# Chunks of every second 128-row block change places in the images of a block inverse, in a two-layer RWKV/RetNet/attention trunk

## The chip, the cores and the metric

The kernel runs on one NeuronCore of a Trainium2 chip. The metric is the device time of the whole program in microseconds (us). TensorE multiplies matrices into eight PSUM banks, VectorE (DVE) and ScalarE (ACT) read them out, GpSimd (POOL) splits weights, SyncE (SP) issues the DMAs. TensorE is a 128x128 array; a product whose operands have 64 rows and 64 columns occupies one of four 64x64 tiles of it. Which one follows from the partitions: the row half is where both operands lie, the column half is where the output lies.

## The reference, cut to what matters

Two layers. Each projects h = rmsnorm(x) (512 x 1024) to 4160 columns for four head groups, and sends their joined, gated outputs through one output projection. The change touches the RWKV-7 group alone (4 heads of 64):

```
def step(state, inp):
    r_t, w_t, k_t, v_t, kk_t, a_t = inp
    s_kk = jnp.einsum('bhij,bhj->bhi', state, kk_t)
    state = (state * w_t[:, :, None, :]
             - s_kk[..., None] * (kk_t * a_t)[:, :, None, :]
             + v_t[..., None] * k_t[:, :, None, :])
    y_t = jnp.einsum('bhij,bhj->bhi', state, r_t)
    return state, y_t
state0 = jnp.zeros((B, H, N, N), jnp.float32)
_, y = lax.scan(step, state0, xs)
```

The kernel computes this recurrence in chunks of 64 positions. Within a chunk the steps form a unit triangular 64x64 system per head, whose inverse T is needed; with it come W and U, and from those the chunk's transition and its output.

## The kernel before

Positions are 512 = 4 blocks t of 128 rows, each of two chunks c of 64. With 4 heads there are 16 matrices "m" = (t, h), each holding two chunks: chunk 0 on partitions 0 to 63, chunk 1 on 64 to 127. So every 64x64 product of one chunk has its operands on row half c.

STEPS (layer_steps) is one list that all engines follow. Most of it is projections: per tile of 128 output columns eight slices, each three products of 512 columns (L663 to L665: high x high, low x high, high x low). In the part that matters here a projection is cut into quarters (two slices, six products), and `mid[i]` and `after[i]` place the small steps between the quarters, where ScalarE and VectorE have time to evict what TensorE made. `mid[i]` stands inside job i//2 of the list mq0, mq1, mk0, mk1, mv0, mv1, moba_g0, ...

The steps that the change touches, in order:

- `factors` (DVE): alpha (L1423) and rho (L1425), the operands AR, one multiplication of 128x1024 each; the transposed alpha rows go to BA.
- `scores` (PE, L775 and L776): per block 8 products of 64x64 on 128 columns, masked into SC by DVE (L1447); SC holds 16 matrices by (t, h).
- SyncE sends the A part of SC through memory, DVE inverts 16x16 diagonal blocks (`block_rows`, last L1464), SyncE writes them to t_scratch and tt_scratch (L441, eight small stores) and reads back whole images Ti and TiT (`inverses_back`, L441, two loads of 512 KB). The next weight load (L459) is issued behind them. GpSimd splits a weight tile into high and low (L588, L595).
- `chunk_b` (PE L864, eviction ACT L1210): SC times V, one bank at mid[2], one at mid[3].
- `inverse_x`, `inverse_y`, `inverse_yt` (PE, all by each_matrix, L808; evictions ACT L1174, DVE L1470 and L1477) for level 16, then x and yt for level 32, at mid[4] to mid[8]: 32 products a visit. The first waits for the loads of the images.
- `chunk_uw` (PE L877, eviction ACT L1216) at mid[10]: four bank jobs in banks 7, 5, 6, 7. ScalarE has the retention's square roots (`ret_root`, L1260) ahead of these evictions.
- `chunk_gh`, `chunk_q`, `chunk_y1` (PE, by_chunk, L909 to L917): the row half is chunk c, the column half is head hh, bank c. These loops go round all four tiles.

`begin` makes TensorE wait until the bank of a job has been read; `end` signals that it is full. The table bank_jobs gives each job its bank.

## Time and profile before

| | us |
|---|---|
| median of 3 runs (648.99 to 649.96) | 649.53 |
| the profiled execution | 649.84 |
| its span | 647.9 |
| TensorE busy in it | 623.8 (96%) |
| VectorE, ScalarE, GpSimd busy | 359.5, 255.0, 250.4 |

TensorE's granted clock is 0.99 of full speed over the span. Busy time of TensorE is the union of its matmuls' modelled durations, so what a loop costs is better read from the start of its first product to the start of the first product behind it. One f32 product leaves two MATMUL records, so a count of records is twice that of products; a projection's product leaves one. The table of the costliest groups gives for each line the busy time, the mean duration of one record, and the idle time ahead.

### The profile page before, as it was taken

Reading aid. Unit: us, or ns where it says so; the run is one execution under the profiler, and the core shown is the slowest. Engines: PE = TensorE matmul, PEld = TensorE weight load, DVE = VectorE, ACT = ScalarE, POOL = GpSimd, SP = SyncE. Lnnn points to the kernel's source line nnn. Section 1 sums busy time; section 2 is a strip of 40 time slices with the busy share of each in tenths; the row PEclk is TensorE's granted clock in tenths of the full one; section 3 lists DMA queues with packets and bytes.
Section 4 is the critical chain, followed back from the end, with each engine's and each line's share of the span. In section 5 each row is a group of like instructions: output and inputs, shape, how many; then the busy total and the mean of one; then the engine's idle time right before and its main releaser. Section 6 shows DMA issues by size and latency. Waiting matters only on the chain.

```text
span 647.9 us, 11976 instructions
## 1 busy us (share of the span) xinstructions
PE 623.8 (96%) x4939; PEld 495.9 (77%) x4939; DVE 359.5 (55%) x615; ACT 255.0 (39%) x491; POOL 250.4 (39%) x192
## 2 busy tenths in 40 slices
PE   4999999999999999999999999999999999999994
PEld 3777878888877776878877787888787777687884
DVE  4838965441148557783262896645123765688433
ACT  4463422432135436443345442242213535534421
POOL 3663644315513123446515353431461313154620
PEclk9999999999999999999989999999999999999997
DMA  8775633327222121355543233241822122125503
GB/s 245 225 243 148 159 98 87 85 51 166 70 62 67 34 66 32 97 147 159 168 113 98 65 98 98 67 107 17 180 82 67 34 67 56 43 65 179 147 0 129
DMA packets 122615, 66.76 MB, mean 103 GB/s; under 512 B 31359, under 2 KB 115907, under 8 KB 122435
## 3 DMA queue, kind: packets, MB, share of 16 engines
q1 hardware_dynamic: 122562, 66.02, 37.8%
q8 instruction: 39, 0.64, 0.4%
q14 instruction: 14, 0.11, 0.0%
HBM read 55.78 MB, written 10.22 MB: 102 GB/s over the span
## 4 chain that ended last, share of the span: by engine, by line
PE 90%; DVE 3%; ACT 2%; DMA 2%; issue 1%; SPq 0%; DVEq 0%; ACTq 0%
PE bank L663 24%; PE bank L664 22%; PE bank L665 22%; PE bank L808 3%; PE bank L761 2%; PE bank L822 2%; PE bank L849 2%; DMA pages<-in_x_dram 2%; PE bank L833 1%; PE bank L775 1%; DVE act_lo L1339 1%; PE bank L933 1%; PE bank L968 1%; PE bank L864 1%; PE bank L984 1%
## 5 line engine op out<-in xcount | busy, mean ns | idle before, releaser
L595 POOL TENSOR_TENSOR w_lo<-w_raw,w_hi 128x512 fp32r<-128x512 f32 x164 | 226.3, 1403 | 314.2 <-ACT w_hi L1062 314.2
L663 PE MATMUL bank<-act_hi,w_hi 128*128 128x512 f32 x656 | 267.2, 407 | 1.8 <-DVE act_lo L1665 1.3
L665 PE MATMUL bank<-act_lo,w_hi 128*128 128x512 f32 x656 | 256.1, 390 | 0.0
L664 PE MATMUL bank<-act_hi,w_lo 128*128 128x512 f32 x656 | 256.1, 390 | 0.0
L663 PEld LDWEIGHTS bank<-act_hi,w_hi 128*128 128x128 f32 x656 | 123.1, 188 | 40.7 <-issue 14.5
L665 PEld LDWEIGHTS bank<-act_lo,w_hi 128*128 128x128 f32 x656 | 123.1, 188 | 26.6
L664 PEld LDWEIGHTS bank<-act_hi,w_lo 128*128 128x128 f32 x656 | 123.4, 188 | 23.9 <-issue 1.4
L1062 ACT ACTIVATE w_hi<-w_raw 128x512 fp32r<-128x512 f32 x142 | 81.3, 622 | 51.4 <-PE bank L665 47.4
L1151 ACT ACTIVATE pages<-bank 128x512 f32<-128x512 f32 x24 | 14.4, 598 | 111.6 <-PE bank L665 111.6
L588 POOL TENSOR_TENSOR w_hi<-w_raw,constants 128x512 fp32r<-128x512 f32 x22 | 23.4, 1085 | 58.0 <-DMA w_raw<-in_w_in_dram 46.2
L1676 DVE TENSOR_TENSOR x_or_y<-x_or_y,bank 128x512 f32<-128x512 f32 x16 | 11.0, 688 | 37.6 <-PE bank L665 37.6
L1184 ACT ACTIVATE pages<-pages,small 128x128 f32<-128x128 f32 (+3 forms) x32 | 17.8, 558 | 18.2 <-DVE small L1508 18.2
L1383 DVE SCALAR_TENSOR_TENSOR pages<-bank,params,pages 128x511 f32<-128x511 f32 (+1 forms) x14 | 10.4, 743 | 25.8 <-ACT pages L1098 25.8
L1134 ACT ACTIVATE x_or_y<-bank 128x512 f32<-128x512 f32 x16 | 9.6, 598 | 36.3 <-PE bank L665 36.3
L1503 DVE SCALAR_TENSOR_TENSOR pages<-bank,bias 128x128 f32<-128x128 f32 (+3 forms) x32 | 14.8, 484 | 15.5 <-PE bank L822 15.5
L1098 ACT ACTIVATE pages<-bank,params_derived 128x512 f32<-128x512 f32 (+1 forms) x14 | 9.6, 687 | 32.9 <-PE bank L665 32.3
L808 PEld LDWEIGHTS bank<-pages 64*64 64x64 f32 x640 | 19.4, 135 | 3.6 <-issue 3.6
L808 PE MATMUL bank<-pages 64*64 64x64 f32 x640 | 20.8, 220 | 0.0
L1477 DVE COPY_PREDICATED pages<-level_mask,bank 128x512 f32<-128x512 uint8 x8 | 6.0, 745 | 23.8 <-PE bank L808 23.8
L1673 DVE TENSOR_TENSOR pages<-pages 128x512 f32<-128x512 f32 x12 | 10.9, 912 | 13.7 <-ACT pages L1069 13.6
L1638 DVE RECIPROCAL pages<-pages 128x256 f32<-128x256 f32 x8 | 13.7, 1734 | 8.4 <-ACT pages L1260 8.4
L1440 DVE SCALAR_TENSOR_TENSOR x_or_y<-x_or_y,bank 128x512 f32<-128x512 f32 x16 | 10.9, 684 | 13.2 <-ACT x_or_y L1134 13.2
(178 smaller groups left out, 726.9 us busy)
## 6 DMA issues: line engine op xcount, KB each, us to landing
w_raw<-in_w_in_dram SPq DMA_DIRECT2D x66, 512.0 KB, 4.1
w_raw<-in_w_out_dram SPq DMA_DIRECT2D x16, 512.0 KB, 3.9
x_scratch<-x_or_y SPq DMA_DIRECT2D x16, 256.0 KB, 4.6
x_or_y<-x_scratch SPq DMA_DIRECT2D x16, 256.0 KB, 2.7
pages<-in_x_dram SPq DMA_DIRECT2D x4, 512.0 KB, 8.9
out_dram<-pages SPq DMA_DIRECT2D x4, 512.0 KB, 4.0
bias_scratch<-pages SPq DMA_DIRECT2D x1, 1280.0 KB, 7.4
constants<-in_consts_dram SPq DMA_DIRECT2D x1, 1064.5 KB, 6.5
```

Source lines behind the costliest of these rows:

```text
L588: pool.tensor_tensor(w_hi[:, i % HI, k, :], raw, const("one").unsqueeze(2).to_broadcast([P, H, P]), ALU.mult).then_inc(s("w_high_pool"), 1)
L595: ins = pool.tensor_tensor(w_lo[:, i % LO, k, :], w_raw[:, i % RAW, k, :], w_hi[:, i % HI, k, :].bitcast(F32), ALU.subtract)
L663: mm(b[:, :], hi, act_hi[:, k, :], start=n == 0, stop=False)
L664: mm(b[:, :], lo, act_hi[:, k, :], start=False, stop=False)
L665: ins = mm(b[:, :], hi, act_lo[:, k, :], start=False, stop=n == KT - 1)
L761: ins = pe.transpose(b[:, t * P:(t + 1) * P], src[:, p, t * P:(t + 1) * P], ident)
L808: ins = mm(b[r, i * CH:(i + 1) * CH], lhs[r, 8 * g + i, :], rhs[r, 8 * g + i, :], start=True, stop=True)
L1062: go(w_hi[:, i % HI, k, :], w_raw[:, i % RAW, k, :], ACT.Copy).then_inc(s("w_high"), 1)
L1151: go(dst, ps(job, layer)[:, :], ACT.Copy).then_inc(done(job, layer), 1)
L1184: go(pb, pb, ACT.Exp, bias=row_max[:, n:n + 1], accum_out=row_sum[:, n:n + 1]).then_inc(s("prob"), 1)
L1503: ins = stt(PB[:, hh, c0:c0 + w], ps(job, layer)[:, c0:c0 + w], 0.125, bias[:, 2 * p + hh, T - w:T], ALU.mult, ALU.add)
L1638: mark(dve.reciprocal(v, v))
```

## The change

The two chunks of an odd block t swap partitions in what is laid out by their own positions: AR holds their columns in swapped places (chunk_place), so the alpha rows and BA do too. The images Ti, TiT and Xm become two halves s of eight matrices j, where a half holds one chunk of even blocks and the other of odd ones. SC keeps its partitions but orders its matrices with even blocks first (slot). All loops on images run over IMAGE: (j, odd, c). The two chunk_b steps become one at mid[3]. Bank of uw3: 4 in place of 7. The images are read back by eight loads of 128 KB, alpha and rho are written by three multiplications each, and chunk_q adds to swapped places.

```diff
+def chunk_place(c):
+    return c ^ 1 if c // 2 % 2 else c
+def slot(t, h):
+    return (t % 2 * (NT // 2) + t // 2) * HEADS + h
+IMAGE = [(j, odd, c) for j in range(2 * HEADS) for odd in range(2) for c in range(2)]
...
-    for i, step in [(2, ("chunk_b", 0)), (3, ("chunk_b", 1)), (INV0, ("inverse_x", 16)), ...
+    for i, step in [(3, ("chunk_b",)), (INV0, ("inverse_x", 16)), ...
...
-            layer += [(f"uw{t}", (7, 5, 6, 7)[t], 1) for t in range(NT)]
+            layer += [(f"uw{t}", (7, 5, 6, 4)[t], 1) for t in range(NT)]
...
-                load(Ti, t_scratch.rearrange("m q y -> q m y"), "t_back")
-                load(TiT, tt_scratch.rearrange("m q y -> q m y"), "t_back")
+                for image in range(2):
+                    for r in range(2):
+                        slots = lambda v, c: v.rearrange("(o j) (c q) y -> q c o j y", o=2, c=2)[:, c, image ^ r]
+                        load(Ti[head_rows(r), image], slots(t_scratch, r), "t_back")
+                        load(TiT[head_rows(r), image], slots(tt_scratch, image), "t_back")
...
-                        each_matrix(f"x{n}_{g}", SC[:, :, 128:192], Ti, g)
+                    banks = [begin(f"x{n}_{g}", layer) for g in range(2)]
+                    for j, odd, c in IMAGE:
+                        r, o = head_rows(c), head_rows(c ^ odd)
+                        ins = mm(banks[c][o, j * CH:(j + 1) * CH], SC[r, 2 * HEADS * odd + j, 128:192], Ti[r, c ^ odd, j, :], start=True, stop=True)
...
-                        each_matrix(f"y{n}_{g}", TiT, Xm, g)
+                        r, o = head_rows(c ^ odd), head_rows(c)
+                        ins = mm(banks[c ^ odd][o, j * CH:(j + 1) * CH], TiT[r, c, j, :], Xm[r, c, j, :], start=True, stop=True)
...
-                        each_matrix(f"yt{n}_{g}", Xm, TiT, g)
+                        r = head_rows(c ^ odd)
+                        ins = mm(banks[c][r, j * CH:(j + 1) * CH], Xm[r, c, j, :], TiT[r, c, j, :], start=True, stop=True)
...
-                def each_matrix(job, lhs, rhs, g):
-                    b = begin(job, layer)
-                    for i in range(8):
-                        for c in range(2):
-                            r = slice(64 * c, 64 * c + 64)
-                            ins = mm(b[r, i * CH:(i + 1) * CH], lhs[r, 8 * g + i, :], rhs[r, 8 * g + i, :], start=True, stop=True)
-                    end(ins, job, layer)
...
+                def chunk_b():
+                    banks = [begin(f"b{odd}", layer) for odd in range(2)]
+                    for j, odd, c in IMAGE:
+                        r, o = head_rows(c), head_rows(c ^ odd)
+                        t, h = 2 * (j // HEADS) + odd, j % HEADS
+                        ins = mm(banks[odd][o, j * CH:(j + 1) * CH], SC[r, slot(t, h), 0:64], rows["v"][r, t, h * N:(h + 1) * N], start=True, stop=True)
...
+                    for j, odd, c in IMAGE:
+                        r, o = head_rows(c ^ odd), head_rows(c)
+                        t, h = 2 * (j // HEADS) + odd, j % HEADS
+                        b = ps(f"uw{t}", layer)
+                        ins = mm(b[o, h * P:(h + 1) * P], TiT[r, c, j, :], BA[r, t * HEADS + h, :, :], start=True, stop=True)
...
+                    def placed(to, a, b, name):
+                        to, a, b = (v.rearrange("p (b o x) t -> p b o x t", o=2, x=2) for v in (chunks(to), a, b))
+                        tt(to[:, :, 0], a[:, :, 0], b[:, :, 0], ALU.mult).then_inc(s(name), 1)
+                        for x in range(2):
+                            tt(to[:, :, 1, 1 - x], a[:, :, 1, x], b[:, :, 1, x], ALU.mult).then_inc(s(name), 1)
```

On TensorE, in layer 0, the end of tile mq0's and the first part of mq1's projection. Before, with the first chunk_b visit (L864) ahead of the retention's products (L984, L989, L968):

```order
515 L664 MATMUL bank<-act_hi,w_lo 128x512
516 L665 MATMUL bank<-act_lo,w_hi 128x512
517 L864 MATMUL bank<-pages 64x64 x16
518 L663 MATMUL bank<-act_hi,w_hi 128x512
519 L664 MATMUL bank<-act_hi,w_lo 128x512
520 L665 MATMUL bank<-act_lo,w_hi 128x512
```

And after the change, where the products of chunk_b (now L891) stand, behind the retention's (there L1015, L1020, L999):

```order
525 L999 MATMUL bank<-pages 128x128 x8
526 L685 MATMUL bank<-act_hi,w_hi 128x512
527 L686 MATMUL bank<-act_hi,w_lo 128x512
528 L687 MATMUL bank<-act_lo,w_hi 128x512
529 L685 MATMUL bank<-act_hi,w_hi 128x512
530 L686 MATMUL bank<-act_hi,w_lo 128x512
531 L687 MATMUL bank<-act_lo,w_hi 128x512
532 L891 MATMUL bank<-pages 64x64 x32
```

The first visit is gone, the second has 32 products where it had 16. On SyncE, the loads of the images before the change:

```order
37 L441 DMA t_scratch<-pages 32x16x16 x4
38 L441 DMA tt_scratch<-pages 32x16x16 x4
39 L441 DMA pages<-t_scratch 128x16x64
40 L441 DMA pages<-tt_scratch 128x16x64
41 L459 DMA w_raw<-in_w_in_dram 128x8x128 x13
```

And after it (L441 is L459 there, the weight loads are L477):

```order
38 L459 DMA tt_scratch<-pages 32x16x16 x4
39 L459 DMA pages<-t_scratch 64x8x64
40 L459 DMA pages<-tt_scratch 64x8x64
41 L459 DMA pages<-t_scratch 64x8x64
42 L459 DMA pages<-tt_scratch 64x8x64
43 L459 DMA pages<-t_scratch 64x8x64
44 L459 DMA pages<-tt_scratch 64x8x64
45 L459 DMA pages<-t_scratch 64x8x64
46 L459 DMA pages<-tt_scratch 64x8x64
47 L477 DMA w_raw<-in_w_in_dram 128x8x128 x13
```

Eight issues stand where two stood, ahead of the weight loads.

## Rows read from the trace of the kernel before

**Rows 1.** The page: the chain that ended last, by engine and by line.

```profile
PE 90%; DVE 3%; ACT 2%; DMA 2%; issue 1%; SPq 0%; DVEq 0%; ACTq 0%
PE bank L663 24%; PE bank L664 22%; PE bank L665 22%; PE bank L808 3%; PE bank L761 2%; PE bank L822 2%; PE bank L849 2%; DMA pages<-in_x_dram 2%; PE bank L833 1%; PE bank L775 1%; DVE act_lo L1339 1%; PE bank L933 1%; PE bank L968 1%; PE bank L864 1%; PE bank L984 1%
```

**Rows 2.** The page's costliest groups: count, busy us, mean ns, idle before.

```profile
L808 PE MATMUL bank<-pages 64*64 64x64 f32 x640 | 20.8, 220 | 0.0
```

**Rows 3.** Timeline of TensorE, layer 0, chunk_b and inverse_x: start us, us, what.

```profile
139.55 0.39 PE L665 MATMUL bank<-act_lo,w_hi 128*128 128x512 f32 x1
139.87 1.15 PE L864 MATMUL bank<-pages 64*64 64x64 f32 x32
140.94 0.50 PE L663 MATMUL bank<-act_hi,w_hi 128*128 128x512 f32 x1
141.28 0.39 PE L664 MATMUL bank<-act_hi,w_lo 128*128 128x512 f32 x1
...
151.06 2.08 PE L808 MATMUL bank<-pages 64*64 64x64 f32 x64
153.08 0.50 PE L663 MATMUL bank<-act_hi,w_hi 128*128 128x512 f32 x1
```

**Rows 4.** The same timeline at chunk_uw, in brackets the idle time and its end.

```profile
182.41 2.84 PE L877 MATMUL bank<-pages 64*64 64x128 f32 x48
185.76 1.09 PE L877 MATMUL bank<-pages 64*64 64x128 f32 x16 [0.52 <-ACT pages L1216]
186.79 0.50 PE L663 MATMUL bank<-act_hi,w_hi 128*128 128x512 f32 x1
```

**Rows 5.** The same timeline at scores: first of four rows of eight; what follows.

```profile
87.45 0.47 PE L775 MATMUL bank<-pages 64*64 64x128 f32 x8
...
88.55 0.50 PE L663 MATMUL bank<-act_hi,w_hi 128*128 128x512 f32 x1
```

**Rows 6.** The same timeline at chunk_gh: "g", start of "h", what follows.

```profile
189.77 1.16 PE L909 MATMUL bank<-pages 64*64 64x64 f32 x64
190.75 0.33 PE L913 MATMUL bank<-pages 64*64 64x64 f32 x6
...
192.87 0.50 PE L663 MATMUL bank<-act_hi,w_hi 128*128 128x512 f32 x1
```

**Rows 7.** TensorE in layer 1: the first inverse_x, the first product of mk1.

```profile
460.48 2.08 PE L808 MATMUL bank<-pages 64*64 64x64 f32 x64
...
471.01 0.39 PE L663 MATMUL bank<-act_hi,w_hi 128*128 128x512 f32 x1
```

**Rows 8.** Timeline of VectorE, layer 0: the last work ahead of the bonus.

```profile
79.87 1.40 DVE L1429 SCALAR_TENSOR_TENSOR pages<-pages,params 128x512 f32<-128x512 f32 x2
```

**Rows 9.** SyncE: small stores and second image load, both layers; landing of both loads.

```profile
137.00 1.92 SPq L441 DMA_DIRECT2D t_scratch<-pages  x4
...
142.88 1.47 SPq L441 DMA_DIRECT2D pages<-tt_scratch  x1
...
DMA to landing us min/median/max: 4.7/5.7/6.6
...
453.66 1.54 SPq L441 DMA_DIRECT2D pages<-tt_scratch  x1
...
DMA to landing us min/median/max: 4.4/5.4/6.3
```

**Rows 10.** Timeline of GpSimd, layer 1: the split of mk1's weights.

```profile
464.66 2.52 POOL L595 TENSOR_TENSOR w_lo<-w_raw,w_hi 128x512 fp32r<-128x512 f32 x2
```

**Rows 11.** Timeline of ScalarE, layer 0: square roots of the retention, evictions of uw.

```profile
184.08 1.15 ACT L1260 ACTIVATE pages<-pages 128x512 f32<-128x512 f32 x2
185.14 1.55 ACT L1216 ACTIVATE pages<-bank 128x512 f32<-128x512 f32 x3
```

**Rows 12.** TensorE in layer 1, within chunk_gh's "h": a pause.

```profile
502.69 0.27 PE L914 MATMUL bank<-pages 64*64 64x64 f32 x1 [0.79 <-issue]
```

More of the change, by code:

```diff
@@ L140, in layer_steps @@
     after[4] += [("retain_values", 1), ("retain_out", 1)]
-    for i, step in [(2, ("chunk_b", 0)), (3, ("chunk_b", 1)), (INV0, ("inverse_x", 16)), (INV0 + 1, ("inverse_y", 16)), (INV0 + 2, ("inverse_yt", 16)),
+    for i, step in [(3, ("chunk_b",)), (INV0, ("inverse_x", 16)), (INV0 + 1, ("inverse_y", 16)), (INV0 + 2, ("inverse_yt", 16)),
                     (INV0 + 3, ("inverse_x", 32)), (INV0 + 4, ("inverse_yt", 32)), (9, ("ret_stat",)), (10, ("chunk_uw",)),
@@ L791, in inverse_y @@
                         pe.wait_ge(*read(f"x{n}_{g}", layer))
-                        each_matrix(f"y{n}_{g}", TiT, Xm, g)
+                    banks = [begin(f"y{n}_{g}", layer) for g in range(2)]
+                    for j, odd, c in IMAGE:
+                        r, o = head_rows(c ^ odd), head_rows(c)
+                        ins = mm(banks[c ^ odd][o, j * CH:(j + 1) * CH], TiT[r, c, j, :], Xm[r, c, j, :], start=True, stop=True)
+                        if j == 2 * HEADS - 1 and odd:
+                            end(ins, f"y{n}_{c ^ odd}", layer)
                 def inverse_yt(n):
@@ L852, in attend_values @@
                         end(ins, f"moba_y{p}", layer)
[L854 to L865 removed]
+                def chunk_b():
+                    for q in range(2):
+                        pe.wait_ge(*read(f"rows_v{q}", layer))
+                    banks = [begin(f"b{odd}", layer) for odd in range(2)]
+                    for j, odd, c in IMAGE:
+                        r, o = head_rows(c), head_rows(c ^ odd)
+                        t, h = 2 * (j // HEADS) + odd, j % HEADS
+                        ins = mm(banks[odd][o, j * CH:(j + 1) * CH], SC[r, slot(t, h), 0:64], rows["v"][r, t, h * N:(h + 1) * N], start=True, stop=True)
+                        if j == 2 * HEADS - 1 and c:
+                            end(ins, f"b{odd}", layer)
                 def chunk_uw():
```

92 lines of the change are left out of this document (43 added, 49 removed).

## The prediction

> **What bounds the kernel now.** I read the chain that ended last first: TensorE stands for 90% of it, and three quarters of that are the projections' three products (L663 to L665) [rows 1]. So a microsecond of TensorE's time is worth a microsecond of the span, unless something else becomes late. The by-line table next: the inverse's products at L808 are 640 records and 20.8 us [rows 2]; with the two other loops of the same kind (L864 and L877) they are what the change works on. Then the timeline of TensorE, for what a visit to each loop costs from its first product to the first projection product behind it. (One f32 product leaves two MATMUL records; I count records.)
>
> Two-tile loops, row half c against column half c: 32 records of L864 go from 139.87 to 140.94, 1.07 us; 64 of L808 from 151.06 to 153.08, 2.02 us [rows 3]. L877, with 128 columns moving instead of 64, runs 16 records in 185.76 to 186.79, 1.03 us, and the whole visit is 182.41 to 186.79, 4.38 us [rows 4]. Loops that already go round all four tiles: 32 records of 128 columns in 87.45 to 88.55, 1.10 us [rows 5], and by_chunk, 192 records of 64 columns in 189.77 to 192.87, 3.10 us [rows 6]. Per record, 31.6 ns become 16.1 ns, and 64 ns become 34 ns, entry and exit within. So four tiles do run at twice the pace of two in this very kernel, and at both widths that the change needs.
>
> **The products, part by part.** Which loops really take four tiles is read from the row half and the column half of each new product. inverse_x has row c, column c^odd: four tiles. inverse_y has row c^odd, column c: four. chunk_b and chunk_uw: four. inverse_yt has row c^odd and column c^odd: it keeps to the two diagonal tiles, in the order 0,1,1,0. So of the five inverse visits in a layer three gain (x16, y16, x32) and two do not (yt16, yt32).
>
> A 64-record visit of 2.02 us keeps its entry and exit, and its 32 pairs become 16 groups of four. The 32-record visit at L864 is such a one of 16 groups: 1.07 us [rows 3]. Gain 2.02 - 1.07 = 0.95 us; three visits, two layers: **5.7 us**.
>
> chunk_b: two visits of 32 records become one of 64, in 16 groups, so one visit of 1.07 us goes. With it go its edges: the projection products stand about 0.23 us apart, but 0.32 us ahead of the visit (139.55 to 139.87) and 0.34 us behind it (140.94 to 141.28) [rows 3], 0.20 us more. 1.27 us a layer, **2.5 us**.
>
> chunk_uw: 64 records in 4.38 us, of them a wait for ScalarE: the fourth bank job is in bank 7 again, which ScalarE has to empty first. 48 records at the 16-record pace less one exit end at about 185.1, the fourth starts at 185.76, so 0.65 us is the wait [rows 4]. The table of banks gives uw3 bank 4, last read by ScalarE for the retention long before: no wait. The rest, 3.73 us, is 32 pairs, of 0.11 us by 16 records in 1.03 us with the edges off; 16 groups in place of 32 pairs save 16 x 0.11 = 1.76 us (the scores loop does 8 groups in 1.10 us with both edges, so 16 groups are 1.10 + 0.88 = 1.98 us, the same within 0.01). 0.65 + 1.76 = 2.4 us a layer, **4.8 us**. The second layer shows the same visits at the same lengths (L808 at 460.48 too is 2.08 us for 64) [rows 7].
>
> inverse_yt: bounds are no change and the loss of all overlap where two products of one tile follow each other. by_chunk's "h" part issues two products of one tile in a row and still keeps the four-tile pace, 128 records from 190.75 to 192.87 [rows 6]; the nearest row says no cost. I take 0; a tenth slower would be 4 x 0.2 = 0.8 us.
>
> Sum on TensorE: 5.7 + 2.5 + 4.8 = **13.0 us**.
>
> A rule of the Trainium skill speaks against half of this. The rows first: both two-tile loops at L864 and L808 write one bank from both row halves, and their pairs overlap [rows 3]; the four-tile loops of now give each bank one row half only [rows 5, 6]. The Trainium skill, TensorEngine Tiling (Array Packing), Restrictions and Gotchas, says that different row tiles cannot access the same PSUM bank simultaneously. Of the new loops inverse_x and inverse_y keep one row half per bank; chunk_b, chunk_uw and inverse_yt do not. By that rule L864 and L808 could not overlap now, and they do, on disjoint partitions, so I do not follow it; what it would make of the time is the third rival.
>
> **What it adds.** VectorE: alpha and rho become three multiplications each. L1425 is followed by others, and the last VectorE work for the scores and the bonus ends at 79.87 + 1.40 = 81.3, while TensorE reaches the scores at 87.45 [rows 5, 8]. Four more small instructions a layer, even at the 0.7 us that each of the two at 79.87 takes, are 2.8 us against 6.2 us: hidden, **0**. SyncE: the two 512 KB loads of the images become eight of 128 KB, and L808's first visit waits for all. This is the one place where a wait is near. Layer 0: the second load is issued at 142.88 and lands 6.6 us later, 149.5; TensorE gets there at 151.06 now, and 1.27 us earlier without b0, 149.8. Layer 1: issued at 453.66, lands after 6.3 us, 460.0; TensorE at 460.48 now, 459.2 then [rows 7, 9]. VectorE's chain ahead of the loads does not hang on TensorE's visits, so the landing stays and the margin shrinks. Eight issues at the pitch of the small ones (four in 1.92 us, about 0.53 us apart [rows 9]) take 4.2 us, so the last is out some 3.7 us after the first. Bounds: hidden wholly (0), or six issues of 0.53 us = 3.2 us added behind the present landing, which makes 2.9 us of waiting in layer 0 and 4.0 us in layer 1. The bytes and their 256-byte pieces are the same, and the present loads need longer to move than eight issues need to be made, so I take the landing as it is: 0 in layer 0, 0.8 us in layer 1, **0.8 us**. What is queued on SyncE behind them are the weight loads of mk1 and on; GpSimd has mk1 split at 464.66 + 2.52 = 467.2 and TensorE starts it at 471.0 [rows 7, 10]. That start comes 1.27 + 2 x 0.95 = 3.2 us earlier, less the wait of 0.8: 468.6, still behind 467.2.
>
> **What is late next.** Both banks of a visit now fill together at its end, so their two evictions come after it. Between two visits stand at least two quarters of a projection (2.98 us behind uw [rows 4, 6]), against two evictions of a little over 0.5 us each. The tight one is chunk_gh: it waits for all four uw evictions, which ScalarE begins at 185.14, behind the table load and the square roots of the retention [rows 11]. Three took 1.55 us, so four end at about 187.3. The visit uw itself would end at 182.4 + 2.0 = 184.4, and gh came 2.98 us behind uw's end (186.79 to 189.77): 187.4. Hidden by 0.1 us; I take 0, and at most 0.3 us a layer. A pause of 0.79 us inside h in layer 1, which no engine ends [rows 12], may come, go or move: 0, with 0.8 us either way in the range.
>
> **Sum.** 13.0 - 0.8 = 12.2 us. The profiled execution took 649.84 us (span 647.9), 0.3 above the median of 649.53; 649.53 - 12.2 = **637.3 us**.
>
> **Rivals.**
> 1. The loads are late. For it: the margin of 0.5 us in layer 1 is used up already, and nothing in the trace is a load of half the partitions. Against it: same bytes, same pieces. At the upper bound 2.9 + 4.0 = 6.9 us of waiting: 649.53 - 13.0 + 6.9 = 643.4. Half of that gives 640.
> 2. Slower than before: the new loads do not overlap. If each of the eight only moved once the one ahead had landed, each with the 4.4 us that is the shortest landing seen for an image load [rows 9], the images come after 8 x 4.4 = 35 us instead of some 7, 28 us late in each layer: 649.5 - 13.0 + 2 x 28 = 692. It decides for slower from 7 us of delay a layer on. Against it: the small stores go out 0.53 us apart and the two loads, 0.4 us apart, land together within 7 us [rows 9].
> 3. Row halves that share a bank shut each other out, once four tiles are in flight. Then chunk_b keeps its second 0.95 us and uw its 1.76 us a layer: 5.4 us less gain, 642.7. In favour: no four-tile loop of now does it; against: the two-tile loops do.
> 4. The change does not do what it says: order or operands keep even x and y at two tiles. What is left is the merged visit's edges (0.2) and uw's wait (0.65) in two layers, 1.7 us: 647.8. Against it: by_chunk.
>
> **Chances.** Forecast (636 to 639) 0.76; rival 1 0.11; rival 2 0.02; rival 3 0.07; rival 4 0.03; the last 0.01 is a gh or weight wait that nobody sees. The range reaches from 13.0 us of gain with no wait and the pause gone, 635.7, to the half of rival 1, 640.8, and leaves out rivals 3, 4, 2 and the upper part of 1, less than 2 in 10. A measurement of this kernel can tell about 0.2% (1.3 us) from no change. Faster by more: 0.96 (forecast, rivals 1, 3 and 4); within: 0.01; slower: 0.03.
>
> **What would show it.** Right: x16, y16, x32 visits of about 1.1 us and yt visits still of 2.0; one b visit of 1.1; uw about 2.0 with no idle time in it; gh at once behind its projection products. The landing of the last image load near 149.5 and 460.0 on the clock of the trace before, and an idle time ahead of the first x16 visit in layer 1 of under 1 us. Wrong: idle time named by a DMA there in both layers (rival 1), b or uw at the old pace while x is at the new (rival 3), yt longer than 2.1 us, or a wait of TensorE for ScalarE ahead of gh.

## The result, and the profile after

The changed kernel takes 642.22 us (median of four, 640.64 to 643.98) beside 649.75 for the kernel before: ratio 0.988, interval 0.985 to 0.992. It is faster by 1.2%; the prediction said 637.3, 1.9%. Two more sets of the same kernel gave 640.6 (0.986, 0.984 to 0.987) and 642.58 (0.988, 0.986 to 0.991). The median of all twelve executions is 641.2, 3.9 us above the forecast. The profiled execution took 640.64 us, span 638.5, against 649.84 and 647.9 before.

The page of the changed kernel: busy times, the chain by engine, and the lines on which it rests (shares of the span). L685 to L687 are now the three projection products, L812 inverse_x, L459 the image loads, L836 inverse_yt.

```profile
PE 611.5 (96%) x4939; PEld 484.7 (76%) x4939; DVE 359.6 (56%) x623; ACT 254.0 (40%) x491; POOL 248.2 (39%) x192
PE 85%; DVE 5%; DMA 3%; SPq 3%; issue 2%; ACT 1%; DVEq 0%; ACTq 0%
PE bank L685 23%; PE bank L687 21%; PE bank L686 21%; SPq L459 3%; PE bank L851 2%; PE bank L878 2%; PE bank L783 2%; DMA pages<-in_x_dram 2%; PE bank L862 1%; PE bank L836 1%; DMA pages<-tt_scratch 1%; DVE pages L1502 1%; PE bank L798 1%; PE bank L812 1%; PE bank L964 1%
```

TensorE still holds the chain, but where [rows 1] had nothing from the issuing queue, SyncE's issues at L459 now stand in it with 3%, and the transfer of tt_scratch with 1%. L459 is a helper: it issues the eight image loads and the small stores ahead of them. In both layers the chain now leaves TensorE for VectorE's block inversions (L1502), goes through these stores and loads, and comes back to TensorE at the first inverse_x; that is why VectorE's share rose from 3% to 5%.

TensorE around chunk_b and the first inverse visits in layer 0, to be read beside [rows 3]: start, us, what, in brackets idle time and its end.

```profile
145.38 0.40 PE L687 MATMUL bank<-act_lo,w_hi 128*128 128x512 f32 x1
145.70 1.16 PE L891 MATMUL bank<-pages 64*64 64x64 f32 x64
146.80 0.50 PE L685 MATMUL bank<-act_hi,w_hi 128*128 128x512 f32 x1
...
149.42 0.39 PE L687 MATMUL bank<-act_lo,w_hi 128*128 128x512 f32 x1
151.27 1.16 PE L812 MATMUL bank<-pages 64*64 64x64 f32 x64 [1.46 <-DMA pages<-tt_scratch]
152.36 0.50 PE L685 MATMUL bank<-act_hi,w_hi 128*128 128x512 f32 x1
...
157.37 1.16 PE L823 MATMUL bank<-pages 64*64 64x64 f32 x64
158.46 0.50 PE L685 MATMUL bank<-act_hi,w_hi 128*128 128x512 f32 x1
...
161.41 2.08 PE L836 MATMUL bank<-pages 64*64 64x64 f32 x64
163.42 0.50 PE L685 MATMUL bank<-act_hi,w_hi 128*128 128x512 f32 x1
```

All 64 records of chunk_b take 145.70 to 146.80, 1.10 us, where two visits of 32 took 1.07 each. inverse_x and inverse_y (L823) take 1.09 in place of 2.02. inverse_yt keeps its 2.01. But ahead of inverse_x TensorE now stands idle for 1.46 us.

The same view at chunk_uw and chunk_gh, beside [rows 4, 6], and ScalarE's row of the four evictions between them, beside [rows 11].

```profile
179.85 1.98 PE L907 MATMUL bank<-pages 64*64 64x128 f32 x64
181.75 0.50 PE L685 MATMUL bank<-act_hi,w_hi 128*128 128x512 f32 x1
...
184.42 0.39 PE L687 MATMUL bank<-act_lo,w_hi 128*128 128x512 f32 x1
184.93 1.16 PE L940 MATMUL bank<-pages 64*64 64x64 f32 x64
```
```profile
182.58 2.04 ACT L1249 ACTIVATE pages<-bank 128x512 f32<-128x512 f32 x4
```

uw takes 1.90 us, not 4.38, and does not wait within. chunk_gh starts 0.51 us behind the start of the last projection product, where 0.32 is usual (149.25 to 149.57 in the first experiment below is an undisturbed one): 0.19 us late. The uw evictions end at 184.62, 0.31 us ahead of it, so they are the likely cause; experiment 9 shows it.

SyncE's eight image loads in layer 0, first two and last, and behind them the weight loads; beside [rows 9].

```profile
142.43 0.69 SPq L459 DMA_DIRECT2D pages<-t_scratch  x1
143.16 0.63 SPq L459 DMA_DIRECT2D pages<-tt_scratch  x1
...
147.23 0.64 SPq L459 DMA_DIRECT2D pages<-tt_scratch  x1
148.30 3.25 SPq L477 DMA_DIRECT2D w_raw<-in_w_in_dram  x3
```

They go out 0.69 us apart ((147.23 - 142.43) / 7). The last lands 4.0 us later by the view of SyncE's issues: 151.2, against 149.5 before, although the first is issued at about the same time. From first issue to last landing that is 8.8 us, where the two loads needed 7.0. In layer 1 it is 446.95 to 455.45, 8.5 us, where the two loads needed 6.8. TensorE's waits, and the first inverse_x of layer 1:

```profile
PE bank L812 <- DMA pages<-tt_scratch: 2.6, 2, 1.5
```
```profile
455.49 1.16 PE L812 MATMUL bank<-pages 64*64 64x64 f32 x64 [1.17 <-DMA pages<-tt_scratch]
```

The account of the two profiled executions, from the shift between projection products that answer to each other:

| term, both layers | predicted us | measured us |
|---|---|---|
| chunk_b merged | +2.5 | +2.6 |
| x16, y16, x32 by their own length | +5.7 | +5.6 |
| inverse_yt | 0 | 0 |
| chunk_uw | +4.8 | +4.9 |
| wait for the image loads | -0.8 | -2.8 |
| chunk_gh behind the uw evictions | 0 | -0.4 |
| output stores at the end | not in it | -0.6 |
| sum | 12.2 | 9.3 |

The spans differ by 9.4. In the last term TensorE's last product ends 10.0 us earlier (629.6 against 639.6), and the four output stores then land later: the last 5.4 us after its issue against 4.8. The page's group of DMA issues, after and then before (count, KB, median us to landing):

```profile
out_dram<-pages SPq DMA_DIRECT2D x4, 512.0 KB, 4.3
```
```profile
out_dram<-pages SPq DMA_DIRECT2D x4, 512.0 KB, 4.0
```

These 2.9 us bring 637.3 to 640.2, the fastest of the twelve executions, but not to their median of 641.2 or to the 642.2 of the first set. The rest is the subject of experiments 5 to 7.

### The profile page after: what moved, and what is told of

It is laid out like the page before. It is cut to its first block, busy times and chain, and to the rows that moved or that the text cites. A ratio compares the mean times of both kernels' runs of the same rounds, so it can differ in the third digit from the quotient of the medians.

```text
span 638.5 us, 11998 instructions
## 1 busy us (share of the span) xinstructions
PE 611.5 (96%) x4939; PEld 484.7 (76%) x4939; DVE 359.6 (56%) x623; ACT 254.0 (40%) x491; POOL 248.2 (39%) x192
## 4 chain that ended last, share of the span: by engine, by line
PE 85%; DVE 5%; DMA 3%; SPq 3%; issue 2%; ACT 1%; DVEq 0%; ACTq 0%
PE bank L685 23%; PE bank L687 21%; PE bank L686 21%; SPq L459 3%; PE bank L851 2%; PE bank L878 2%; PE bank L783 2%; DMA pages<-in_x_dram 2%; PE bank L862 1%; PE bank L836 1%; DMA pages<-tt_scratch 1%; DVE pages L1502 1%; PE bank L798 1%; PE bank L812 1%; PE bank L964 1%
## 5 line engine op out<-in xcount | busy, mean ns | idle before, releaser
L685 PE MATMUL bank<-act_hi,w_hi 128*128 128x512 f32 x656 | 267.0, 407 | 1.8 <-DVE act_lo L1706 1.3
L687 PE MATMUL bank<-act_lo,w_hi 128*128 128x512 f32 x656 | 256.1, 390 | 0.0
L685 PEld LDWEIGHTS bank<-act_hi,w_hi 128*128 128x128 f32 x656 | 123.1, 188 | 40.5 <-issue 14.6
L687 PEld LDWEIGHTS bank<-act_lo,w_hi 128*128 128x128 f32 x656 | 123.2, 188 | 26.6
L1714 DVE TENSOR_TENSOR pages<-pages 128x512 f32<-128x512 f32 x12 | 10.9, 908 | 13.1 <-ACT pages L1100 12.9
L1516 DVE COPY_PREDICATED pages<-level_mask,bank 128x512 f32<-128x512 uint8 x8 | 5.5, 738 | 22.4 <-PE bank L836 22.4
L1510 DVE COPY_PREDICATED pages<-level_mask,bank 128x512 f32<-128x512 uint8 x4 | 2.7, 732 | 25.9 <-PE bank L823 25.9
L1221 ACT ACTIVATE pages<-bank 128x384 f32<-128x384 f32 (+1 forms) x24 | 11.4, 530 | 14.8 <-PE bank L862 14.8
```

The source lines that it names most:

```text
L685: mm(b[:, :], hi, act_hi[:, k, :], start=n == 0, stop=False)
L687: ins = mm(b[:, :], hi, act_lo[:, k, :], start=False, stop=n == KT - 1)
```

## Experiments

**1. Four loads to wait for, not eight.** If the wait is made by the number of issues ahead of the landing that inverse_x needs, then inverse_x, which reads Ti alone, should be made to wait for Ti alone. The edit puts Ti's four loads first and moves the wait for TiT's four to inverse_y.

```diff
                         load(Ti[head_rows(r), image], slots(t_scratch, r), "t_back")
-                        load(TiT[head_rows(r), image], slots(tt_scratch, image), "t_back")
+                for image in range(2):
+                    for r in range(2):
...
+                        load(TiT[head_rows(r), image], slots(tt_scratch, image), "tt_back")
...
-                        pe.wait_ge(s("t_back"), 128 * (layer + 1))
+                        pe.wait_ge(s("t_back"), 64 * (layer + 1))
...
+                    pe.wait_ge(s("tt_back"), 64 * (layer + 1))
                     for g in range(2):
```

> The changed kernel, but the four loads of Ti go out first and the first inverse_x waits for them alone; the loads of TiT follow and the first inverse_y waits for them. Theory A (TensorE's visits gained 13.1 us as summed, and what was missing is the wait for eight loads, 1.5 and 1.1 us): no idle time ahead of the first inverse_x, span about 2.7 us shorter than the changed kernel's 638.5, so 635.8, and the run of the profile at about 638. Theory B (the loads only move the wait): idle time of over 1 us appears ahead of the first inverse_y. Theory C (the executions of the changed kernel that took 643 to 644 us at a mean granted clock of 0.988 to 0.990 do so because of the pause ahead of inverse_x): without the pause all executions here lie within 1 us of each other at a clock of 0.992 or more; its rival, that the pause has no part in it, expects the same spread of 3 us.

Measured: 637.67 us (four, 636.91 to 638.36), ratio 0.982 (0.979 to 0.984); span 634.8, 1.0 us less than expected. The four lie 1.5 us apart at clocks of 0.992 to 0.996, nearer to theory C's 1 us than to its rival's 3. TensorE at the same place (the projection lines are L688 to L690 here, inverse_x L815):

```profile
149.25 0.39 PE L690 MATMUL bank<-act_lo,w_hi 128*128 128x512 f32 x1
149.57 1.16 PE L815 MATMUL bank<-pages 64*64 64x64 f32 x64
150.66 0.50 PE L688 MATMUL bank<-act_hi,w_hi 128*128 128x512 f32 x1
```

No idle time there, and none in layer 1 (451.66) or ahead of inverse_y. Ti's last load lands at 147.37, TiT's at 151.1, long before inverse_y. The offset to the changed kernel is 1.53 us at this place and 1.26 in layer 1; that is the whole of the waits. A third piece, 0.87 us, lies at the boundary of the layers and has nothing to do with the edit by its code: there the changed kernel's profiled execution ran one stretch at half clock, and this one did not. A stretch of the windows table (us, busy times, PEclk, DMA share, GB/s), changed kernel:

```profile
322.70:326.00 3.30, 3.30 (x18) 3.30 (x17) 2.51 (x4) 1.26 (x2) 0.00 (x0) 0.50 1.14 312
```

And this kernel:

```profile
322.70:326.00 3.30, 2.77 (x15) 2.24 (x14) 3.26 (x7) 1.88 (x4) 0.00 (x0) 1.00 0.79 191
```

The three together are the 3.7 us between the spans, 638.5 and 634.8. A second set of this kernel gave 638.1 (four, 636.97 to 639.42), ratio 0.982 (0.980 to 0.984). Its profiled execution does have the half-clock stretch at the boundary of the layers, and so it is the cleaner comparison: span 636.0 against 638.4 for the changed kernel's profile of experiment 5, on the same chip, 2.4 us, with waits of 1.38 and 1.09 us in the latter and none here.

**2. Two whole loads, the swap of chunks left out.** The same question from the other side: is it the pieces or the half partitions? The images then hold the wrong chunk for odd blocks, so the RWKV outputs are not the reference's; all products run as in the changed kernel.

```diff
-                for image in range(2):
-                    for r in range(2):
-
-                        slots = lambda v, c: v.rearrange("(o j) (c q) y -> q c o j y", o=2, c=2)[:, c, image ^ r]
-                        load(Ti[head_rows(r), image], slots(t_scratch, r), "t_back")
-                        load(TiT[head_rows(r), image], slots(tt_scratch, image), "t_back")
+                load(page(3).rearrange("p (m c) -> p m c", m=MATS), t_scratch.rearrange("m q y -> q m y"), "t_back")
+                load(page(5).rearrange("p (m c) -> p m c", m=MATS), tt_scratch.rearrange("m q y -> q m y"), "t_back")
...
-                        pe.wait_ge(s("t_back"), 128 * (layer + 1))
+                        pe.wait_ge(s("t_back"), 32 * (layer + 1))
```

> The changed kernel with the images read back by the two 512 KB loads of the kernel before, so the chunks of odd blocks are not where the products take them from: the result leaves out the swap of places in the images. Prediction's term: images land at about 149.5 and, in layer 1, 6.8 us after the first load's issue; wait ahead of the first inverse_x 0 in layer 0 and 0.8 us in layer 1, span 638.5 - 2.6 + 0.8 = 636.7. Theory A says the same. If the pitch of eight issues is not the cause, the waits stay 1.5 and 1.1 us and the span 638.5.

Measured: 637.04 us (four, 636.9 to 637.85), ratio 0.981 (0.979 to 0.983); span 634.9. No wait in either layer; the offsets to the changed kernel are 1.48 and 1.20 us. SyncE:

```profile
142.32 0.38 SPq L459 DMA_DIRECT2D pages<-t_scratch  x1
142.74 1.44 SPq L459 DMA_DIRECT2D pages<-tt_scratch  x1
144.23 5.13 SPq L477 DMA_DIRECT2D w_raw<-in_w_in_dram  x3
```

The landing is 149.0 in layer 0 and 452.6 in layer 1, in time both times, in layer 1 only just: TensorE starts inverse_x there at 452.66. So even the 0.8 us that the prediction allowed for layer 1 is not there with two loads, and everything that TensorE waited for in the changed kernel came from the cut into eight. The span is 1.8 us below the 636.7 expected: the 0.8 is not there, the end of the program is 0.6 us shorter, as in the kernel before, and 0.4 is spread over small differences. The time lies near the prediction's 637.3, but the two are not the same sum: the 0.8 us of waiting is missing here, and the 0.4 us at chunk_gh, which the prediction left out, is in it.

Why is there no wait in layer 1? In the kernel before, the first image load there went out late. SyncE in layer 1 of that kernel, and the landing of its last two small stores:

```profile
448.36 2.08 SPq L441 DMA_DIRECT2D tt_scratch<-pages  x4
453.24 0.38 SPq L441 DMA_DIRECT2D pages<-t_scratch  x1
```
```profile
DMA to landing us min/median/max: 1.9/2.6/3.3
```

The last small store took 3.3 us to land, not 1.9, and the image loads wait for it: they went out 2.8 us behind the end of the stores' issues (450.44), where it is 1.4 us in layer 0 of that kernel and in both layers of the changed kernel and of this one. So the margin of 0.5 us at 460.48, on which the prediction's 0.8 rests, held a delay of 1.4 us that did not come back.

**3. The cut alone.** The kernel before, its two image loads cut into eight of 128 KB with the same bytes to the same places; nothing else.

```diff
-                load(Ti, t_scratch.rearrange("m q y -> q m y"), "t_back")
-                load(TiT, tt_scratch.rearrange("m q y -> q m y"), "t_back")
+                for image in range(2):
+                    for r in range(2):
+                        for dst, src in ((Ti, t_scratch), (TiT, tt_scratch)):
+                            load(dst[head_rows(r), 8 * image:8 * image + 8, :], src.rearrange("m q y -> q m y")[head_rows(r), 8 * image:8 * image + 8, :], "t_back")
...
-                            pe.wait_ge(s("t_back"), 32 * (layer + 1))
+                            pe.wait_ge(s("t_back"), 128 * (layer + 1))
```

> The kernel before with its two image loads cut into the eight of 128 KB. Theory A: the last lands 1.7 us later in layer 0 (151.2 on the clock of the trace before, TensorE there at 151.06: a wait of about 0.1 to 0.2 us), and in layer 1 a second later than its first issue by 8.5 us (461.7 against 460.48: a wait of up to 1.2 us). Span 647.9 + about 1. The prediction's term (the landing stays): no wait, 647.9.

Measured: 652.27 us (nine, 651.14 to 653.31), ratio 1.004 (1.003 to 1.005); span 650.3, 2.4 above before. Its waits, and the first inverse_x (L810):

```profile
PE bank L810 <- DMA pages<-tt_scratch: 2.1, 2, 1.1
```
```profile
151.97 2.08 PE L810 MATMUL bank<-pages 64*64 64x64 f32 x64 [1.09 <-DMA pages<-tt_scratch]
```

The landings are 151.93 and 462.36, some 2.4 us later than the 149.5 and 460.0 of [rows 9]. From first issue to last landing it is 9.7 and 8.3 us, against 7.0 and 6.8; the last piece alone took 4.9 us to land in layer 0, which is why the wait there is 1.09 and not the 0.1 to 0.2 expected. TensorE is 1.3 us less early here than in the changed kernel and still waits 1.09 and 1.00 us. In layer 1 the wait has the late small store in it as well, which took 3.2 us to land here too. This kernel's output stores are 0.6 us late as well, so that term belongs to the cut loads, not to the tiles. 2.1 and 0.6 are 2.7; the span grew by 2.4, because the first projection product came 0.3 us earlier in this execution.

**4. Two tiles, but the merged visit and the fourth bank.** What the change gives without any four-tile loop (rival 4): the kernel before with both chunk_b steps at mid[3] and uw3 in bank 4.

```diff
-    for i, step in [(2, ("chunk_b", 0)), (3, ("chunk_b", 1)), ...
+    for i, step in [(3, ("chunk_b", 0)), (3, ("chunk_b", 1)), ...
...
-            layer += [(f"uw{t}", (7, 5, 6, 7)[t], 1) for t in range(NT)]
+            layer += [(f"uw{t}", (7, 5, 6, 4)[t], 1) for t in range(NT)]
```

> The kernel before with two parts of the change alone: both chunk_b visits at mid[3], one behind the other on two tiles, and uw3 in bank 4. Expected by the sum of the prediction: 0.2 us of edges and 0.65 us of waiting a layer, 1.7 us less than before, span 646.2. If the four tiles gave nothing in the changed kernel, its other 7.7 us would have to come from here too, 638.5.

Measured: 647.43 us (ten, 646.43 to 648.33), ratio 0.996 (0.995 to 0.998); span 645.4, 2.5 below before. TensorE at chunk_b (L864) and chunk_uw (L877):

```profile
145.39 2.08 PE L864 MATMUL bank<-pages 64*64 64x64 f32 x64
147.40 0.50 PE L663 MATMUL bank<-act_hi,w_hi 128*128 128x512 f32 x1
...
181.68 3.71 PE L877 MATMUL bank<-pages 64*64 64x128 f32 x64
185.32 0.50 PE L663 MATMUL bank<-act_hi,w_hi 128*128 128x512 f32 x1
```

The merged visit of 64 records takes 2.01 us, less than two of 32 (2.14), and with the 0.2 us of edges around the visit that is gone it saves 0.36 us a layer. uw takes 3.64 us, 0.74 less than in [rows 4]. Twice 0.36 + 0.74 is 2.2 us, not the 1.7 expected; the other 0.3 of the span is there before the first projection product. 2.2 us of the 13.1 are therefore no matter of tiles; beside the changed kernel's 1.10 and 1.90 us, the four tiles themselves are worth 0.91 us at chunk_b and 1.74 us at chunk_uw: the same 64 records in about half the time.

**5. The changed kernel once more.** The first set spread over 3.3 us, so the same kernel ran again beside the second set of experiment 1's.

> The changed kernel unaltered, for the spread of its executions: 640.6 and 641.2 at a mean granted clock of 0.993, 643.3 and 644.0 at 0.990 and 0.988. Theory C (the pause ahead of the first inverse_x lowers the clock in part of the executions): a share of about a third or more of them at 0.990 or less and at 643 or more. Its rival (the split is chance, as for the kernel before, 4 of 18 of whose executions were at 0.990 and 1.3 us above its median): the same share as before, about 1 in 5, and a median of 641 to 642.

Measured: 640.6 us (four, 640.22 to 641.28), ratio 0.986 (0.984 to 0.987). The mean granted clock of the four was 0.993, 0.991, 0.991, 0.992. None is at 0.990 or less, so this set speaks for the rival, not for theory C. Together with the first set it left two groups, about 640 to 641, and 643 and more, the latter with a clock of 0.990 or less. The question was what takes the clock away in some executions of this kernel, and seldom in those of experiments 1 and 2.

> The kernel of e1_ti_first unaltered, beside e5 on the same chip. Theory A: 3.5 us less than the changed kernel's undisturbed executions, 637.3 to 637.8. Theory C: no execution at a granted clock of 0.990 or less. Its rival: about 1 in 5 at 0.990, 639 to 640.

That set is the 638.1 given above; one of its four executions (639.42) has a clock of 0.989, the others 0.992 to 0.996. Theory C expected none at 0.990 or less, and this kernel has no pause at inverse_x.

**6. A longer pause at the same place.** Theory: the pause ahead of inverse_x itself brings down the granted clock behind it, now and then at its present length. Then a long one should do so always. In the changed kernel the first inverse_x waits for the landing of mk1's weights as well.

```diff
                         pe.wait_ge(s("t_back"), 128 * (layer + 1))
+                        i = layer * len(STREAM) + STREAM.index("mk1")
+                        pe.wait_ge(s(f"w_loaded{i % RAW}"), 16 * (i // RAW + 1))
```

> The changed kernel, whose first inverse_x also waits for the landing of the next weight tile (mk1), 2.1 us behind the last image load in both layers: pauses of 3.6 and 3.1 us in place of 1.5 and 1.1. By the waits alone 2 x 2.1 = 4.2 us more, span 642.7. Theory C: the trace shows a stretch at the granted clock of 0.5 at or behind the pause, mean clock under 0.990 in most executions, and 1.5 us or more beyond the 4.2 for each such stretch. Its rival: the clock stays at 0.992 to 0.994 and the time at 645 (run of the profile).

Measured: 648.54 us (ten, 646.57 to 651.0), ratio 0.999 (0.997 to 1.000); span 646.5. The waits add up to 7.2 us, 4.6 more than in the changed kernel, but the span is 8.0 longer. TensorE behind the pause (the trace names no releaser for it, "issue"; that it is the weights' landing follows from the edit):

```profile
153.38 1.20 PE L814 MATMUL bank<-pages 64*64 64x64 f32 x64 [3.72 <-issue]
154.50 0.79 PE L685 MATMUL bank<-act_hi,w_hi 128*128 128x512 f32 x1
155.09 0.63 PE L686 MATMUL bank<-act_hi,w_lo 128*128 128x512 f32 x1
```

The windows table of the pause and the two stretches behind it:

```profile
core 0: us, PE busy (x) PEld busy (x) DVE busy (x) ACT busy (x) POOL busy (x), PEclk, DMA share, GB/s
150.00:153.20 3.20, 0.00 (x0) 0.00 (x0) 0.00 (x0) 0.00 (x0) 0.00 (x0) 1.00 1.08 289
154.40:157.70 3.30, 3.30 (x21) 2.16 (x13) 0.00 (x0) 1.09 (x2) 3.30 (x4) 0.50 0.32 82
157.80:161.10 3.30, 3.30 (x42) 2.41 (x41) 0.00 (x0) 1.09 (x2) 3.30 (x4) 1.00 0.60 160
```

Behind the stretch and its length stand the busy times with their counts; PEclk is the share of full speed that was granted. After a pause of 3.72 us the clock stands at 0.50 (1.2 GHz) from about 154.4 and is back at 1.00 (2.4 GHz) by 157.8; the projection products stand 0.43 us apart in place of 0.23. Layer 1 shows the same from 461.6. All ten executions have a mean clock of 0.980 to 0.989, where the changed kernel's had 0.988 to 0.993. The 3.4 us that the waits leave over are two such stretches, 1.7 us each. Whether both came in all ten is not shown: a stretch of 1.7 us is 0.003 of mean clock, and the four executions at 0.989 (646.57 to 648.16) would by that have one less than the profiled one at 0.986, which has three: these two and one at the boundary of the layers.

**7. The changed kernel a third time.** To see whether an execution of the slower group has such a stretch at this very place.

> The changed kernel unaltered, once more, for the share of its executions at a granted clock of 0.990 or less: so far 2 of 8, of the kernel before 9 of 31. If the short pauses (1.5 and 1.2 us) bring such executions, again about half as in the first set, and a median near 642; if they are chance, a median of 640.5 to 641.

Measured: 642.58 us (four, 640.82 to 642.9), ratio 0.988 (0.986 to 0.991). The profiled execution, 642.72 us with span 640.6, is one of the slower group. TensorE at the first inverse_x, and the windows behind it:

```profile
151.59 1.16 PE L812 MATMUL bank<-pages 64*64 64x64 f32 x64 [1.99 <-DMA pages<-tt_scratch]
152.68 0.59 PE L685 MATMUL bank<-act_hi,w_hi 128*128 128x512 f32 x1
153.07 0.63 PE L686 MATMUL bank<-act_hi,w_lo 128*128 128x512 f32 x1
```
```profile
153.00:156.30 3.30, 3.30 (x16) 2.29 (x16) 0.00 (x0) 0.89 (x2) 3.19 (x3) 0.50 0.79 215
156.40:159.70 3.30, 3.30 (x59) 2.42 (x59) 0.00 (x0) 1.09 (x2) 3.30 (x4) 1.00 0.27 48
```

In the first profiled execution the same place stayed at full clock:

```profile
152.40:155.70 3.30, 3.30 (x38) 2.49 (x34) 0.00 (x0) 1.09 (x2) 2.20 (x3) 1.00 1.14 279
```

Here the load landed later, the pause was 1.99 in place of 1.46 us, and behind it the clock halved: products 0.43 us apart. Against the first profiled execution 0.6 us are lost by the longer pause and 1.5 by the stretch, and that is the whole 2.1 us between the spans (638.5 and 640.6). Layer 1's pause in the same execution, 1.28 us, has no such stretch behind it. Over all executions, those with a mean clock of 0.990 or less are 5 of 12 for the changed kernel (2, 0 and 3 of four in its three sets), all at 642.4 us or more, and 1 of 20 for the four-tile kernels without this pause (experiments 1, 2, 8 and 9). The kernel before, which has no pause there either, has it in 10 of its 38 executions beside these, at about 1 us above its median; experiment 4's kernel in none of ten, and experiment 3's, with pauses of 1.09 and 1.00 us, in 1 of nine. So the mean clock also falls without it. That the pause is a place where it can fall is shown by two profiles; that it makes the changed kernel's slower executions more frequent is likely beside the 1 of 20, and not shown beside the 10 of 38.

**8. Seven loads.** Experiment 1's kernel with the two loads of Ti's lower half joined, 256 KB in one, so that three landings stand ahead of inverse_x.

```diff
+                load(page(3).rearrange("p (m c) -> p m c", m=MATS)[head_rows(0)], t_scratch.rearrange("m (c q) y -> q c m y", c=2)[:, 0], "t_back")
                 for image in range(2):
-                    for r in range(2):
-
-                        slots = lambda v, c: v.rearrange("(o j) (c q) y -> q c o j y", o=2, c=2)[:, c, image ^ r]
-                        load(Ti[head_rows(r), image], slots(t_scratch, r), "t_back")
+                    load(Ti[head_rows(1), image], t_scratch.rearrange("(o j) (c q) y -> q c o j y", o=2, c=2)[:, 1, image ^ 1], "t_back")
...
-                        pe.wait_ge(s("t_back"), 64 * (layer + 1))
+                        pe.wait_ge(s("t_back"), 48 * (layer + 1))
```

> e1_ti_first with the two loads of Ti's lower half as one of 256 KB (its places are not swapped there), so seven loads a layer. No TensorE wait in either, so by theory A the time of e6. The four output stores at the end took 0.6 us longer (landing 5.4 after their issue in place of 4.8) in all three kernels with eight loads a layer than in the three with two: if that hangs on the number of DMAs issued before them, it may change here, and the span with it, by up to 0.6 us; if on eight against two, it stays.

Measured: 637.68 us (four, 637.49 to 637.89), ratio 0.981 (0.980 to 0.983). The same as experiment 1: with no wait at inverse_x, an issue fewer brings nothing there. The last output store lands 5.1 us after its issue, between the 5.4 with eight loads and the 4.8 with two, but it is also issued 0.3 us later. From the first output store's issue (627.94) to the end of the span it is 7.6 us; that is 7.5 with eight loads (631.00 to 638.5 in the changed kernel) and 6.9 to 7.0 with two (640.98 to 647.9 before). So seven loads cost the same 0.6 us as eight.

**9. The square roots one place later.** Experiment 8's kernel with the retention's roots behind the uw evictions on ScalarE, to free chunk_gh.

```diff
-    after[9] += [("ret_root",), ("ret_recip", 0)]
+    after[10] += [("ret_root",), ("ret_recip", 0)]
...
-    for i, step in [(10, ("ret_recip", 1)), (11, ("ret_recip", 2)), (12, ("ret_recip", 3)), (13, ("ret_finish", 0)), (14, ("ret_finish", 1)),
+    for i, step in [(11, ("ret_recip", 1)), (12, ("ret_recip", 2)), (13, ("ret_recip", 3)), (14, ("ret_finish", 0)), (15, ("ret_finish", 1)),
```

> e8_seven_loads with the retention's square roots moved behind the evictions of uw on ScalarE (and the reciprocals and finishes that follow them one place later). In the changed kernel TensorE came to chunk_gh 0.2 us before the last uw eviction was done, in both layers. If that is all, no wait there and 0.4 us less than e8, 637.3, which is hardly more than the spread. If the later reciprocals make the softmax of the attention late on VectorE, a wait of TensorE for ScalarE or VectorE appears behind 190 us and the time rises.

Measured: 636.97 us (four, 636.39 to 637.83), ratio 0.981 (0.979 to 0.982); span 635.7, where experiment 8's was 635.5. From the first product of uw to the first of chunk_gh it is 4.89 us here in both layers, against 5.08 in experiment 8 and in the changed kernel: with the evictions done earlier the 0.19 us are gone, so it was they that held chunk_gh. Projection products further on gave back somewhat more than this; the two kernels cannot be told apart. The best version is therefore any of experiments 1, 8 and 9, at about 637.5 us: 12 us below the kernel before and some 3.5 below the change as made.

## Why the prediction was right and wrong

**What bounds the kernel, and the products: right.** 13.0 us were forecast on TensorE from durations in the trace before, and 13.1 came. The reading that carried it was to look for loops that already go round four tiles [rows 5, 6] and to take whole visits, edges included, rather than the mean of a record: the page gives 220 ns as a record's mean at L808 [rows 2] and, after the change, the same for two tiles (L836) and for four (L891), and so tells nothing:

```profile
L836 PE MATMUL bank<-pages 64*64 64x64 f32 x256 | 8.3, 220 | 0.0
...
L891 PE MATMUL bank<-pages 64*64 64x64 f32 x128 | 2.3, 221 | 0.0
```

These are groups of the by-line table of the changed kernel, with count, busy us and mean ns.

**inverse_yt: right**, 2.01 us as before. Its row and column halves are the same chunk's, and the order 0,1,1,0 costs nothing.

**Rival 3 and the rule behind it: refuted.** chunk_b and chunk_uw write one bank from both row halves and ran 64 records in 1.10 and 1.90 us, the full four-tile pace. The rule in the Trainium skill, TensorEngine Tiling (Array Packing), Restrictions and Gotchas, that different row tiles cannot access the same PSUM bank simultaneously, is not borne out where the partitions written are disjoint; by it these visits would have kept some 2 and 3.6 us.

**VectorE's extra work, mk1's weights, and the little weight on rivals 2 and 4: right.** TensorE nowhere waits for alpha and rho or for mk1; the loads overlap (eight in 8.8 us); the products do take four tiles.

**The loads: wrong, and this is the step that failed: the wait ahead of the first inverse_x, put at 0.8 us, was 2.8.** The prediction said that "the present loads need longer to move than eight issues need to be made, so I take the landing as it is". Two things are wrong in it. The issues were priced at 0.53 us from small stores of another shape; they take 0.69. And even so the issues (4.8 us to the last) are shorter than the present transfer (6.6): the error is to think that only the longer of the two counts. The last piece still needs its own time from issue to landing behind the last issue: 4.0 us here, 3.3 to 4.9 in the profiles with eight loads, nearly what a whole load of 512 KB needed at least (4.4 in [rows 9]). Last issue plus that latency is 147.2 + 4.0 = 151.2, and a sum of this form was to be had: 3.7 us to the last issue, as the prediction worked out itself, and 4.4 us behind it give 8.1 us in place of the 7.0 of before. With first issues at 142.5 and some 453.25, that gives landings of 150.6 and 461.35 against TensorE's 149.8 and 459.2, 0.8 + 2.1 = 2.9 us of waits. Measured were 1.55 and 1.26 us. That the totals agree is luck: by this sum layer 0 comes out too short, because the issues take 0.69 us and not 0.53, and layer 1 too long, because of the late small store, of which the next paragraph speaks. Experiment 3 shows the loss with nothing else changed, experiments 1 and 2 show it gone when TensorE waits for fewer issues or fewer are made. So it was rival 1, at 2.8 of its 6.9 us; it had a chance of 0.11, and by the sum above should have had the most.

In layer 1 the 0.8 us had a second fault, which the text overlooked: it took the landing at 460.0 as what two loads need there. They went out 1.4 us late in that execution, behind a small store that was slow to land (experiment 2). Without this delay TensorE comes 7.35 us after the first issue and not 5.96 (459.2 - 453.24): experiment 2's loads took 7.3 us and made no wait. By the same token the 1.26 us measured in layer 1 would have been some 2.6 had the store been slow again.

**chunk_gh: the mechanism right, the size off by a little.** "Hidden by 0.1" became a wait of 0.19 us a layer, within the "at most 0.3". The four evictions took 2.04 us and began 0.83 behind the end of uw, held by the roots, as foreseen. The prediction set the end of the evictions against TensorE's arrival; between the two the trace has another 0.31 us (184.62 to 184.93), and this it left out.

**The tail: not in the prediction.** 0.6 us more from the first output store's issue to the end. Experiment 3 has them too with two-tile products, experiment 8 with seven loads a layer, and experiment 2 with two loads has not. So they come with the cut loads, though these were long done. Why is open.

**The clock: not in the prediction.** It took a stall to cost its own length. A stall at this place also brings a stretch at half clock behind it in part of the executions, of 1.5 us where it was caught (experiment 7), and at pauses of 3.72 and 3.52 us in the one execution of experiment 6 that was profiled. That all 5 of the slower executions have it there is shown for the one that was profiled and inferred for the others from their clock and time. By that account it is the difference between 640.6 and the medians of 642.2 and 642.6 in two of the three sets. The range ended at 640.8: the waits, gh and the tail alone would have stayed within it, if barely, so that without the two extra microseconds at the loads, or without this term, the range would have held.

**Open.** What decides whether the clock falls behind a pause at this place: in the profiles seven pauses of 1.00 to 1.46 us have no fall behind them, and 1.99, 3.52 and 3.72 us have one each. That is too few to say that length decides. The half-clock stretch at the boundary of the layers, worth 0.9 us, is in the profiled executions of all kernels and sets here except the first of experiment 1; what decides it was not tried. And how often the stretch behind inverse_x comes rests on 12 and 20 executions.

## What to carry to other kernels

When a transfer is cut into n pieces, estimate its last landing as first issue + (n - 1) x issue time of that shape + the landing time of one piece, as it was here in both layers, even where the bytes are the same; set that against when the consumer arrives, and order the pieces so that the first consumer waits only for its own. Where operands can be laid so that row half and column half of 64x64 products differ, take all four tiles: it halves the visits, and what a loop gains is read from whole visits of a loop that does so already. Before a margin is read off two times of one execution, check that neither holds a delay of its own: here a small store that landed 1.4 us late made a margin of 1.9 us look like 0.5. A TensorE stall of two microseconds or more may cost above its length, since a stretch at half clock can follow.

## What the runs showed of the hardware that was not expected

- An image load of 128 KB on 64 partitions costs SyncE 0.69 us to issue (a 512 KB one on 128 partitions lets the next follow after 0.42 us, 142.32 to 142.74), and the last of eight lands 4.0 us after its issue in layer 0 (3.3 to 4.9 us over the profiles, both layers), against 4.7 to 6.6 us for the 512 KB ones of [rows 9] in layer 0.
- Four-tile products from both row halves into one PSUM bank, to disjoint partitions, run at full pace: 64 records in 1.10 us.
- A wait of 1.99 us was followed by 3.3 us at a granted clock of 0.50, once seen in a profile, while one of 1.46 us was not.
- From the first output store's issue to the end of the program it is 6.9 to 7.0 us with two image loads a layer and 7.5 to 7.6 with seven or eight.
- One small store of [rows 9]'s kind landed 3.3 us after its issue, where its like took 1.9, and the image loads behind it went out 1.4 us late.
